# Two transformer layers in one kernel: layer boundaries per token tile, expert outputs returned as float32r pairs, and filler matmuls in PE's waits

### What is the reference?

```python
for layer in range(DEPTH):                    # 2 layers, x is (1, 256, 1024) float32
    mod = silu(c) @ ada_w[layer] + ada_b[layer]
    sh1, sc1, gt1, sh2, sc2, gt2 = jnp.split(mod, 6, axis=-1)
    h = _rmsnorm(x, mix_pre_g[layer]) * (1 + sc1) + sh1
    y = _even_mixer(h) if layer == 0 else _odd_mixer(h)   # attention and pooling / gated delta rule
    x = x + gt1 * _rmsnorm(y, mix_post_g[layer])
    h = _rmsnorm(x, ffn_pre_g[layer]) * (1 + sc2) + sh2
    y = _swiglu(h) if layer == 0 else _moe(h)             # inner width 3584; top 2 of 8 experts
    x = x + gt2 * _rmsnorm(y, ffn_post_g[layer])

def _moe(h, router_w, w_gate, w_up, w_down):
    top_val, top_idx = lax.top_k(t @ router_w, TOP_K)
    top_w = softmax(top_val)
    combine = sum(one_hot(top_idx, N_EXPERTS) * top_w[..., None], axis=1)
    for e in range(N_EXPERTS):
        out = out + combine[:, e:e + 1] * _swiglu(t, w_gate[e], w_up[e], w_down[e])
```

### What does the change do?

- `inverse_root` is now called for each token tile: POOL's inverse roots, DVE's scaling and PE's transposes of tile 0 no longer wait for tile 1 (`x_rstd`, `y_rstd`, `norm_x`, `add_y`, `transpose_h`).
- The expert's tokens are split in two halves of 512 features with a wait each, placed in the first dense tile. The output is scaled by a column `slot_weight` (a product of `place` with the weights), split in `ye_hi` and `ye_lo` as float32r, and returned by two float32r products for each bank in place of one float32 product. These lie in the unused columns of `LH` and `LL`; the banks of `mo` and its order change. DVE makes the fourth part of the next expert's first weights between the two halves of the final additions.
- `spin` puts fixed numbers of float32 matmuls of a constant tile of 128x256 (128x128 in the attention heads) into a bank that is about to be rewritten: 5, 6, 3, 3, 5, 4, 17, 3, 19, 3, 16, 19 and 10 of them at thirteen places, 3 for each of eight heads, and one for each of the two k in each of the eight calls of `ada_products`.
- In the first boundary ACT and DVE split the first weights earlier.

```diff
@@ -40,6 +40,7 @@
 EXTRA_MAX = 3
+PLACED = 3
@@ -214,7 +215,7 @@
     out += [(("mh", 1), 5)]
-    return out + [(("mo", t, n), 4 + 2 * t + n) for t in range(NT) for n in range(2)]
+    return out + [(("mo", t, n), (4, 6, 7, 3)[2 * n + t]) for n in range(2) for t in range(NT)]
@@ -396,11 +398,12 @@
         place = view(1024, NT, P)
-        placew = view(1280, NT, P)
-        placeT = view(1536, NT, P)
+        weight_of = view(1280, NT, 1)
+        slot_weight = view(1282, 1)
+        placeT = actTh[:, 1, 0:NT, :]
+        ye_hi, ye_lo = (a[:, :, P:TOK] for a in (LH, LL))
         msil = view(1792, 1, N)
         mact = view(2304, 1, N)
-        ye = view(3328, D)
         yout = view(4352, NT, D)
@@ -531,9 +537,13 @@
-        def wait_gathered(eng, it):
-
-            eng.wait_ge(lhs_lo, it * 2 + (lhs_count(("o", 2), 4) + 2))
+        def wait_gathered(eng, j, it):
+
+            eng.wait_ge(lhs_lo, it * 2 + (lhs_count(("o", 2), 4) + j + 1))
+
+        def wait_expert_read(eng, it):
+
+            eng.wait_ge(experts_read, it + 1)
@@ -546,7 +556,7 @@
             elif g == PARTS - 1:
-                wait_gathered(eng, it)
+                wait_expert_read(eng, it)
             elif g < PARTS:
@@ -695,6 +705,8 @@
                         pe.wait_ge(lhs_lo, lhs_count(use, part + 1))
+                    if tile == ("mg", 0, 0) and part % 2 == 0:
+                        wait_gathered(pe, part // 2, it)
                     for kk in range(2):
@@ -728,6 +740,12 @@
+            def spin(n, name, a=0, width=TOK):
+
+                wait_free(pe, name)
+                for _ in range(n):
+                    pe.matmul(bank(name)[:, a:a + width], idle_in[:, 0:P], idle_in[:, 0:width], start=True, stop=True)
+
             def transposes(name, sources, it=None):
@@ -761,12 +779,21 @@
                         mm = pe.matmul(bank(name)[:, c:c + 1], w[:, k % 4, c * P:(c + 1) * P], csil[:, k:k + 1], start=(k == TURNED[0] and c == 0), stop=False)
+                    spin(1, ("ein", 0, 0) if (j, h) == (3, 1) else ("ht", 0, 0))
                 mm.then_inc(ada_product, 1)
...
             def transpose_h(w):
-                for j in range(4):
-                    pe.wait_ge(xn_ready, NT * (w + 1))
-                    transposes(("ht", w, j), [xn[:, t, c * P:(c + 1) * P] for c in (2 * j, 2 * j + 1) for t in range(NT)])
+                for t in range(NT):
+                    pe.wait_ge(xn_ready, NT * w + t + 1)
+                    for j in range(4):
+                        name = ("ht", w, j)
+                        if t == 0:
+                            wait_free(pe, name)
+                        for i in range(2):
+                            c = 2 * j + i
+                            mm = pe.transpose(bank(name)[:, i * TOK + t * P:i * TOK + (t + 1) * P], xn[:, t, c * P:(c + 1) * P], ident)
+                        if t == NT - 1:
+                            signal_filled(mm, name)
@@ -776,10 +803,13 @@
+            pe.wait_ge(idle_in_set, 1)
+            spin(5, ("ht", 0, 0))
             pe.wait_ge(const_in, 16)
...
             signal_filled(pe.transpose(bank(("cols", 1))[:, 0:ROWSB], rowsB[0:ROWSB, :], ident[0:ROWSB, 0:ROWSB]), ("cols", 1))
+            spin(6, ("ht", 0, 0))
             pe.wait_ge(csil_ready, 1)
@@ -791,13 +821,16 @@
+            spin(3, ("ein", 0, 0))
             for n in range(4):
...
                     ada_reduce(3 + n)
+            spin(3, ("score", 0))
             pe.wait_ge(roped, NT)
...
                 transposes(("qkt", j), [proj[:, t, c * P:(c + 1) * P] for c in (2 * j, 2 * j + 1) for t in range(NT)])
+            spin(5, ("score", 0))
             for j in range(4):
@@ -849,12 +882,14 @@
                 if 1 <= h <= HEADS:
+                    spin(3, ("pt", h - 1), 3 * P, P)
                     pe.wait_ge(normed, h)
...
                 wait_emptied(pe, ("mix", g))
+            spin(4, ("y", 0, 0, 0))
             for n in range(2):
@@ -863,7 +898,9 @@
+            spin(17, ("ht", 1, 0))
             transpose_h(1)
+            spin(3, ("y", 1, 0, 0))
             def turn_inner(b, t):
@@ -886,7 +923,9 @@
+            spin(19, ("ht", 2, 0))
             transpose_h(2)
+            spin(3, ("oin", 0, 0, 0))
@@ -1000,11 +1039,13 @@
                 per_head(("o1", g), lambda h: attnT[:, 1, h, :], lambda h: v1[:, h, :])
+            spin(16, ("ot", 2))
             turn_output(1)
...
+            spin(19, ("ht", 3, 0))
             transpose_h(3)
@@ -1013,8 +1054,8 @@
             signal_filled(mm, ("route",))
+            spin(10, ("slot",))
             pe.wait_ge(sel_ready, NT)
-            wait_free(pe, ("slot",))
             b = bank(("slot",))
@@ -1032,10 +1073,21 @@
                                        start=(t == 0), stop=(t == NT - 1))
+                        if (j, cc, t) == (1, 0, 0):
+                            mm.then_inc(experts_read, 1)
                 signal_filled(mm, name, it)
+            def turn_places(it):
+
+                name = ("mp",)
+                wait_free(pe, name, it)
+                for t in range(NT):
+                    pe.transpose(bank(name, it)[:, t * P:(t + 1) * P], place[:, t, :], ident)
+                for t in range(NT):
+                    mm = pe.matmul(bank(name, it)[:, TOK:TOK + 1], place[:, t, :], weight_of[:, t, :], start=(t == 0), stop=(t == NT - 1))
+                signal_filled(mm, name, it)
+
             def expert(it):
-                wait_gathered(pe, it)
                 for b in range(NB + 1):
@@ -1043,9 +1095,9 @@
                     if b == 1:
-                        transposes(("mp",), [placew[:, t, :] for t in range(NT)], it)
+                        turn_places(it)
                     if b == NB:
-                        pe.wait_ge(place_ready, it * 4 + 8)
+                        pe.wait_ge(place_ready, it * PLACED + 2 * PLACED)
                         gather(0, it)
@@ -1056,13 +1108,13 @@
                     wait_emptied(pe, ("my", n), it)
-                for t in range(NT):
-                    for n in range(2):
+                    for t in range(NT):
                         name = ("mo", t, n)
                         wait_free(pe, name, it)
-                        signal_filled(pe.matmul(bank(name, it)[:, :], placeT[:, t, :], ye[:, n * N:(n + 1) * N], start=True, stop=True), name, it)
-
-            pe.wait_ge(place_ready, 4)
+                        pe.matmul(bank(name, it)[:, :], placeT[:, t, :], ye_hi[:, 4 * n:4 * n + 4, :], start=True, stop=False)
+                        signal_filled(pe.matmul(bank(name, it)[:, :], placeT[:, t, :], ye_lo[:, 4 * n:4 * n + 4, :], start=False, stop=True), name, it)
+
+            pe.wait_ge(place_ready, PLACED)
             gather(0)
@@ -1167,6 +1219,7 @@
             later_loads()
+            split_until(2)
             modulate(0, (2, 3))
@@ -1355,12 +1408,19 @@
                     if b == 1:
-                        copy_out(("mp",), placeT[:, :, :].rearrange("p t n -> p (t n)"), it, width=TOK)
+                        name = ("mp",)
+                        wait_filled(act, name, it)
+                        act.activation(placeT, bank(name, it)[:, 0:TOK].rearrange("p (t n) -> p t n", t=NT), ACT.Copy)
+                        hand_over(act.activation(slot_weight, bank(name, it)[:, TOK:TOK + 1], ACT.Copy), name, it)
                 split_until(NMOE_HALF, it)
...
                     begin(it + 1)
-                copy_out(("my", 0), ye[:, 0:N], it)
+                for n in range(2):
+                    name = ("my", n)
+                    wait_filled(act, name, it)
+                    act.activation(ye_hi[:, 4 * n:4 * n + 4, :], bank(name, it)[:, :].rearrange("p (c n) -> p c n", c=4), ACT.Copy,
+                                   scale=slot_weight).then_inc(ye_hi_ready, 1)
                 take_gathered(1, it)
@@ -1402,19 +1462,26 @@
+            def inverse_root(out, squares, signal):
+
+                link(pool.tensor_scalar(out, squares, 1.0 / D, EPS, ALU.mult, ALU.add))
+                tell(pool.tensor_tensor(out, out, half_neg[:, 0:1], ALU.pow), signal)
+
             def x_rstd(w):
-                pool.wait_ge(ss_ready, NT * (w + 1))
-                link(pool.tensor_scalar(rstd[:, w, :], ss[:, w, :], 1.0 / D, EPS, ALU.mult, ALU.add))
-                tell(pool.tensor_tensor(rstd[:, w, :], rstd[:, w, :], half_neg[:, 0:NT], ALU.pow), rstd_ready)
+                for t in range(NT):
+                    pool.wait_ge(ss_ready, NT * w + t + 1)
+                    inverse_root(rstd[:, w, t:t + 1], ss[:, w, t:t + 1], rstd_ready)
             def y_rstd(w):
-                pool.wait_ge(ssy_ready, 4 * w + (2 if w == 3 else 4))
-                if w < 3:
-                    link(pool.tensor_tensor(rstdy[:, w, :], ssy[:, w, :, 0], ssy[:, w, :, 1], ALU.add))
-                    link(pool.tensor_scalar(rstdy[:, w, :], rstdy[:, w, :], 1.0 / D, EPS, ALU.mult, ALU.add))
-                else:
```

(54 more changed lines are left out.)

### What does the profiler show before the change?

One profiled execution on the slowest core, in us unless ns is written; L12 is line 12 of the kernel. 1 busy time (PEld: TensorE's weight loads), 2 busy tenths in 40 slices (PEclk: granted clock), 3 DMA queues, 4 the chain that ended last, 5 costly groups with the idle time before them and its releaser, 6 DMA issues.

```text
span 1800.0 us, 24610 instructions
## 1 busy us (share of the span) xinstructions
PE 1671.2 (93%) x7906; PEld 1378.8 (77%) x7906; DVE 1457.1 (81%) x1731; ACT 1113.4 (62%) x1289; POOL 108.1 (6%) x100
## 2 busy tenths in 40 slices
PE   8887999997989986699999999999999999999996
PEld 7665788885768776578788788788788788787885
DVE  2867988877674785579899899899899898898996
ACT  1444544444632522278788788788788787887884
POOL 0000000000342541000000000000000000000000
PEclk9868999999989988799999999999999999999998
DMA  9855888885410400179999899899899899898992
GB/s 349 312 179 199 286 298 297 318 318 165 141 48 24 164 1 26 68 260 363 358 322 371 315 362 376 305 369 376 303 359 378 313 370 359 318 376 301 371 371 100
DMA packets 215790, 490.00 MB, mean 272 GB/s; under 512 B 10300, under 2 KB 11816, under 8 KB 215592
## 3 DMA queue, kind: packets, MB, share of 16 engines
q1 hardware_dynamic: 213096, 482.80, 74.0%
q0 software_dynamic: 1152, 4.19, 0.7%
q10 hardware_dynamic: 1472, 2.12, 0.3%
HBM read 488.04 MB, written 1.05 MB: 272 GB/s over the span
## 4 chain that ended last, share of the span: by engine, by line
PE 82%; DVE 10%; issue 3%; ACT 3%; POOL 1%; DMA 0%; DVEq 0%; SPq 0%; ACTq 0%; POOLq 0%
PE bank L686 23%; PE bank L688 22%; PE bank L687 22%; PE bank L925 4%; PE bank L735 3%; DVE wl L1584 2%; PE bank L1033 2%; PE bank L763 1%; PE bank L1063 1%; ACT wh L1117 1%; PE bank L750 1%; DVE acc L1542 1%; DVE scratch L1834 1%; DVE scratch L1983 1%; DVE xres L1642 1%
## 5 line engine op out<-in xcount | busy, mean ns | idle before, releaser
L1584 DVE TENSOR_TENSOR wl<-ring,wh 128x1024 fp32r<-128x1024 f32 x820 | 966.0, 1223 | 130.8 <-ACT wh L1117 101.2
L1117 ACT ACTIVATE wh<-ring 128x1024 fp32r<-128x1024 f32 x820 | 858.3, 1060 | 343.1 <-PE bank L688 335.6
L686 PE MATMUL bank<-wh,LH 128*128 128x512 f32 x1376 | 555.1, 403 | 22.4 <-DVE wl L1584 11.6
L688 PE MATMUL bank<-wh,LL 128*128 128x512 f32 x1376 | 541.8, 394 | 0.0
L687 PE MATMUL bank<-wl,LH 128*128 128x512 f32 x1376 | 541.2, 393 | 0.0
L686 PEld LDWEIGHTS bank<-wh,LH 128*128 128x128 f32 x1376 | 262.0, 190 | 83.8 <-DVE wl L1584 20.0
L688 PEld LDWEIGHTS bank<-wh,LL 128*128 128x128 f32 x1376 | 261.4, 190 | 56.1
L687 PEld LDWEIGHTS bank<-wl,LH 128*128 128x128 f32 x1376 | 262.1, 190 | 54.0 <-issue 2.6
L686 PE MATMUL bank<-wh,actTh 128*128 128x512 f32 x560 | 220.0, 393 | 2.5 <-DVE actTl L1729 1.5
L688 PE MATMUL bank<-wh,actTl 128*128 128x512 f32 x560 | 218.3, 390 | 0.0
L687 PE MATMUL bank<-wl,actTh 128*128 128x512 f32 x560 | 218.2, 390 | 0.0
(11 more groups left out here) (229 smaller groups left out, 1044.5 us busy)
## 6 DMA issues: line engine op xcount, KB each, us to landing
ring<-in_odd_moe_w_gate SPq DMA_DIRECT2D x112, 1024.0 KB, 7.3
ring<-in_odd_moe_w_up SPq DMA_DIRECT2D x112, 1024.0 KB, 7.2
ring<-in_odd_moe_w_down SPq DMA_DIRECT2D x112, 1024.0 KB, 7.0
ring<-in_ada_w SPq DMA_DIRECT2D x48, 1024.0 KB, 6.4
ring<-in_odd_w_in SPq DMA_DIRECT2D x16, 1024.0 KB, 5.2
ring<-in_even_ffn_w_gate SPq DMA_DIRECT2D x14, 1024.0 KB, 6.0
ring<-in_even_ffn_w_up SPq DMA_DIRECT2D x14, 1024.0 KB, 5.1
ring<-in_even_ffn_w_down SPq DMA_DIRECT2D x14, 1024.0 KB, 7.1
```

Source lines behind the costliest of these rows:

```text
L686: pe.matmul(out, hi, wh[:, w, cols], start=start, stop=False)
L688: return pe.matmul(out, lo, wh[:, w, cols], start=False, stop=stop)
L1117: act.activation(wh[:, g % PARTS, :], w, ACT.Copy).then_inc(hi_ready, 1)
L1584: tt(wl[:, s, :], w, wh[:, s, :].bitcast(F32), ALU.subtract).then_inc(lo_ready, 1)
```

### How long did it take before?

| | before |
|---|---|
| median of 3 runs | 1800.78 us (1796.38 to 1801.71) |
| profiled execution | 1802.17 us, span 1800.0 us |
| mean granted clock of PE | 0.958 |
| PE busy | 1671.2 us (93%) |
| DVE busy | 1457.1 us (81%) |
| ACT busy | 1113.4 us (62%) |
| POOL busy | 108.1 us (6%) |
| transfers | 490.00 MB, mean 272 GB/s |
| chain that ended last | PE 82%, DVE 10%, issue 3%, ACT 3%, POOL 1% |

### What happened to the run time?

Change in run time: -0.31%.

| | before | after |
|---|---|---|
| median | 1801.64 us (20 runs) | 1795.64 us (20 runs) |
| ratio | | 0.9969, 95% interval 0.996 to 0.9978 |
| span of the profiled execution | 1800.0 us | 1792.2 us |
| mean granted clock of PE | 0.958 | 0.968 |
| PE busy | 1671.2 us | 1707.3 us |

A forecast was written before the change was run, and what follows sets the result against it. The prediction took PE to set the time in the experts' loop, and PE's idle time and low clock to cost at the boundaries. It summed 1801 - 16 - 9 - 22 + 9 = 1763 us, range 1742 to 1785.

The forecast's parts named there:

- The experts: Experts' loop: eight float32r return products and no token wait take 2 us off each of eight experts, 16 us.
- some room: Experts' loop: DVE, busy 42.3 of 45 us, and transfers at 363 GB/s have some room, but not much.
- The fillers between the adaLN products: adaLN stage, where PE has no gap: sixteen fillers at 0.43 us each cost up to 7 us.
- The other fillers: Attention stage, three boundaries, routing: higher clock gives back 22 us; fillers outlasting their waits cost some 2 us.
- Boundaries by token tile: Three large boundaries: one tile's scaling and eight transposes leave the chain, about 3 us each, 9 us.
- The rival: Whole kernel: low-clock fillers outlast shortened waits everywhere, DVE limits the experts' loop, about 1812 us; chance of slower 0.04.

### Why was the prediction wrong?

The direction was right, and the size was not: 38 us forecast, 6.0 measured, outside the range. The main cause, and nearly half of the missing 32 us, is the experts' loop: the return of an expert's output did become 2.1 us shorter, but TensorE then waited 1.70 us for weights that VectorE had not yet split, so that eight experts gave 1.4 us in place of 16. The other gains came back at about half their size or two thirds of it, and the one forecast cost, the fillers between the adaLN products, was larger, 12.4 us in place of 7.

1. **The experts: 16 us forecast, 1.4 measured.** The prediction took 2 us off each expert, for a return by eight float32r products and for a shorter wait for the tokens, and said that VectorE had "some room". (It read the return before as eight matmuls; they are four float32 products of two instructions each, and their time was read rightly. The first product of the next expert did not wait for the last LL: LL was ready at 898.74 us, and the product began at 899.62, behind the return.) The return did become 2.1 us shorter. What failed is the step from there to the end: PE, now early, ran out of split weights 5.7 us later and waited 1.70 us for VectorE's remainder of the fifth part (a part is 1024 columns of weights, which ScalarE and VectorE split for PE), which stands behind two additions of 1.50 us. With these two additions cut to 8 of 512 columns the wait was 0.64 us and the kernel 8.4 us faster, 1787.2 us for 1795.6. VectorE was busy for 94% of the window before (42.34 of 45 us), and this average says nothing of the moment: four parts ahead are 5.4 us of PE's time, and at the boundary VectorE does other things for longer. In the last expert nothing follows, and the return there did end 2.5 us earlier, but the last additions wait for VectorE's work on the tokens gathered, so that was lost too.
2. **The fillers between the adaLN products: 7 us forecast, 12.4 measured.** These products, of one column each, make the modulation vectors ahead of the first dense product. The prediction counted 16 x 0.43 us, a price at full clock. The granted clock is 0.50 in this stage, a filler takes 1.06 us and adds 0.85 to the chain. They raise no clock, there is no gap to fill, and the transfers fall behind (a DMA share of 0.63 and 0.22 from 40 us on, against 1.05 without them). Taking out these sixteen alone gave 1783.3 us. This is the largest loss that one edit takes away: without it the kernel would have been 1.0% faster than before rather than 0.3%. The first dense product started only 8.2 us later than before, since the rest of the change gained some 2.6 us or more there (47.67 us without any filler, 46.34 without these sixteen, 50.29 before), a term that the forecast did not have.
3. **The other fillers: 22 less 2 us forecast, 13 measured.** That fillers outside the adaLN stage give back more than they cost was right: between the kernel without any filler (1796.5 us) and the one with all but the adaLN ones (1783.3 us) lie 13.2 us. The term was too large, above all at the boundaries between sublayers, where the forecast put most of it. There the stretch from the end of the work before to the first work after hardly depends on the fillers (11.62, 12.17 and 12.08 us without; 11.22, 11.96 and 11.90 with them when the adaLN ones are gone): after the transposes it is ScalarE and VectorE that make the next operands. The changed kernel has 12.91, 11.96 and 11.91 us; the 12.91 belong to its traced execution, in which the fillers of the first boundary ran at a granted clock of 0.81, for a kernel with the same fillers there had 11.22. The gain that is seen in every trace lies in the routing and the gather behind it, 22.43 us in both kernels without fillers and 18.80 with them, 3.6 us. The stretch from the first dense product to the attention's end and the first output projection were 3.2 and 1.6 us shorter with fillers than in one kernel without them, but no shorter than in the other (90.81 and 25.06 us, against 91.24 and 25.07 with fillers); so where the rest of the 13 us lies stays open. Shortening the fillers to their waits gained nothing overall (1796.0 us): 0.4 and 0.5 us at the second and third boundary stand against 2.7 us lost in the routing at the lower clock.
4. **Boundaries by token tile: 9 us forecast, 4.6 measured without fillers** (12.55 to 11.62, 13.20 to 12.17 and 14.68 to 12.08 us). The prediction took off the scaling of one tile and eight transposes. The transposes by tile do start 1.5 us earlier than in the old order, but they fill all four banks only in their second half, so the first dense product follows 5.19 us after their start in place of 4.03. Going back to the old order of the transposes cost 0.4 us at each of the first two boundaries and 1.3 us at the third. So the eight transposes were mis-sized: at two of three boundaries they gave 0.4 us and not their whole time of some 1.7 us.
5. **The rival** named a kernel at 1812 us, with fillers that outlast everything and VectorE as the limit in the experts. Both halves of it happened, partly: VectorE is what took back the return's saving, and the fillers of the adaLN stage ran at half the clock. They did not outlast the waits everywhere, and the kernel did not become slower.

The Trainium skill, TensorE: Matmul & The Clock Gate, "Wait — 56ns, not 53.3ns?", gives 426.7 ns from matmul to matmul of 512 columns at the low clock and 215.7 ns at the high one. In this case's traces the experts' float32r products follow each other at 0.43 us while the granted clock is 0.50, and at 0.23 us at 1.00: the low one agrees, the high one is 5% above.

### What carries over to other kernels?

Where a saving makes an engine early, ask how far its producer works ahead and what the producer does just then: here four parts ahead, and 1.50 us of additions at the wrong place took back 1.7 of 2.1 us. A filler matmul paid here where a real gap of PE is followed by work whose length the clock decides, as in the gather behind the routing (6.41 us after five fillers, 3.84 after ten); in the stage in which PE has no gap it cost 0.85 of its 1.06 us, and that time is to be taken at the clock of that stage. Add fillers place by place and time them one at a time: here one group cost 12.4 us and the others gave 13.2, and together they looked like nothing. Trace a kernel without fillers more than once before giving them a stage's gain: the attention stage without them took 38.4 us in one trace and 34.1 in another.

### What did the runs show of the hardware that was not expected?

- **The recorded clock at the start is not to be taken as it stands.** In the kernel before it is recorded as 1.00 from 11 to 40 us, yet 32 of the adaLN products of one column take 6.83 us there, 0.213 us each, just as long as in the kernels where 0.50 is recorded (8 in 1.71 us). In the changed kernel, right after the start-up fillers, at 9.31 us, eight of them took 1.02 us, 0.13 each. So before the change this stage already ran at the low clock, and most of the fall of the first slice from 9 to 6 tenths is in the record alone. The Trainium skill, TensorE: Matmul & The Clock Gate, "Seeing it yourself", warns that recorded clock events have been seen to be unreliable, and this stretch bears it out.
- **PE was busy without a gap, and the clock stayed low.** From 20 to 40 us in the changed kernel PE has products of one column with fillers between them, and the granted clock is 0.50 throughout; at the third boundary, with fillers alone, it is 1.00.
- **The start of the same code varies between executions.** The first dense product started at 58.52, 55.44 and 56.93 us in three kernels that are alike up to there, and at 46.34, 47.67 and 46.56 us in three without the adaLN fillers (the last two have no fillers at all). The medians, not one trace, carry the 12.4 us.
